# A fused attention and feed-forward step on eight cores: first loads over two queues, the sample's value row from its own copy of the weights, zero-padded queries, and work spread thinner

### What is the reference?

```python
def _project_in(x, w_in, b_f, w_a2, b_a):
    qa, ka, va, fa, qb, kb, vb, rb, alr, ga, gb = jnp.split(x @ w_in, idx, axis=-1)
    lf = jax.nn.log_sigmoid(fa + b_f)
    lg = jax.nn.log_sigmoid(alr @ w_a2 + b_a) / GLA_TAU
    ...
# "fox": 8 heads x 64, softmax(q k / 8 + c_q - c_k) v, c = cumsum(lf), causal; the sample over 8 pages of cache
# "gla": 4 heads, 64 x 128 state:
#   state = exp(lg) * state + k[:, None] * v[None, :];  o = q @ state   (prompt in blocks of 128)
def _merge(x, o_a, o_b, rb, ga, gb, ...):
    ob = rms_norm(o_b) * gla_norm_g * silu(rb)
    mixed = sigmoid(ga) * (o_a @ w_pa) + sigmoid(gb) * (ob @ w_pb)
    return _layer_norm(ALPHA * x + mixed @ w_o, g, b)
def _ffn(x, w_gate, w_up, w_down, g, b):
    return _layer_norm(ALPHA * x + (silu(x @ w_gate) * (x @ w_up)) @ w_down, g, b)
```

### What does the change do?

The second x tile (k = 1) is loaded in three parts, with its own part of the weights, by ScalarE's queue, while SyncE's queue issues the first; one idle product of TensorE moves from ahead of k = 0 to between k = 0 and k = 1. The `vb` products of the last tile are gone: GpSimd's queue loads the vb weights a second time (8 tiles of 256 KB), VectorE sums weights times the sample's x into one tile, and the product with a matrix of ones, which broadcast the row before, now also sums it. The gla queries `qe` stand in 128 rows with zeros in the other head's half, where before 64 rows were used. In the head loop, ScalarE's eight cache copies go in bursts of 3, 3, 2 and not 4, 4, behind the small pieces of the sample; the gla norm moves one head on; a part of the gates moves behind the pieces. At the end the eight sums of the sample stand one by one between the down products of b and c. Semaphores are merged, and a table says which buffer each weight load uses. The core of the diff:

```diff
-    return k + CH
+    return CH * min(k + 1, PARTED) + max(k + 1 - PARTED, 0)
...
+RAW_OF = [0, 1] * 6 + [2, 3, 0, 1, 2, 0, 1, 0, 1, 0]
...
-GLA_NORM = 5
-HELD = [MINE, LAST]
+GLA_NORM = 6
 TURNS = [("kb", t) for t in TOKENS] + [("v0", t) for t in TOKENS] + [("run", 0), ("late", 0)] \
-    + [("vb0", t) for t in HELD] + [("vb1", t) for t in HELD] + [("v1", t) for t in TOKENS] + PANELS[:10] + [("qB", 0)]
+    + [("vb0", MINE), ("vb1", MINE)] + [("v1", t) for t in TOKENS] + PANELS[:10] + [("qB", 0)]
...
-IDLE_START = 9
+IDLE_START, IDLE_MORE = 8, 1
...
-SL_AT, SPLIT_V = 32, [3, 4]
+SL_AT = 32
+SPLIT_V = {3: range(0, 3), 4: range(3, 6), 5: range(6, 8)}
...
+        vbw = nc.alloc_sbuf_tensor_at("vbw", [P, 2, GV], F32, offset=top[0] - size([P, 2, GV]))
...
+        qe = put("qe", [P, GH, P])
+        enb = nc.alloc_sbuf_tensor_at("enb", [P, 2, P], F32, offset=ALR + 2 * size([P, 2, P]))
...
             for c in range(CH):
                 part = slice(CW * c, CW * c + CW)
-                sp.dma_start(xs[0][:, part], xsrc[:, 0, part]).then_inc(sem(f"x_first{c}"), 16)
+                sp.dma_start(xs[0][:, part], xsrc[:, 0, part]).then_inc(sem(f"x_part{c}"), 16)
                 if c == 0:
-                    sp.dma_start(raw[0][:, 0:first], IN["w_all0"][0][:, 0:first]).then_inc(sem("w_first"), 16)
-            sp.dma_start(raw[0][:, first:whole], IN["w_all0"][0][:, first:whole]).then_inc(sem("w_raw0"), 16)
-            inputs(1)
-            sp.wait_ge(sem("x_first2"), 16)
+                    sp.dma_start(raw[0][:, 0:first], IN["w_all0"][0][:, 0:first]).then_inc(sem("w_first0"), 16)
+            sp.dma_start(raw[0][:, 2 * first:whole], IN["w_all0"][0][:, 2 * first:whole]).then_inc(sem("w_raw0"), 16)
+            sp.wait_ge(sem("x_part2"), 16)
             inputs(2)
             sp.wait_ge(sem("w_raw0"), 16)
             weights_half(1)
...
-            for i in range(2):
-                add_late(f"vb{i}", vbs[0:LROWS, 1, 2 * P * i:2 * P * i + 2 * P])
+            pool.wait_ge(sem("suffix_full"), 5)
+            for k in range(KT):
+                if k > 1:
+                    pool.wait_ge(sem("vb_summed"), k - 1)
+                pool.dma_start(vbw[:, k % 2, :], IN["w_vb"][k]).then_inc(sem(f"vbw_loaded{k % 2}"), 16)
...
-            for h in range(SPLIT_V[0]):
-                add_halves(h)
-            for n in range(len(SPLIT_V)):
-                for p in range(NPAGE // 2 * n, NPAGE // 2 * n + NPAGE // 2):
+            for h in range(FH):
+                for p in SPLIT_V.get(h, []):
                     pool.wait_ge(sem("vc_high"), p + 1)
                     pool.tensor_tensor(vcl[:, p, :], vc[:, p, :], f(vch[:, p, :]), ALU.subtract)\
                         .then_inc(sem("vc_low"), 1)
                     pool.wait_ge(sem("vc_low"), p + 1)
-                add_halves(SPLIT_V[n])
-            for h in range(SPLIT_V[-1] + 1, FH):
                 add_halves(h)
...
+            def idle_work(times):
+                for n in range(times):
+                    last = mm(psum[:, 7, :], idle[:, 0:P], idle[:, :], start=True, stop=True)
+                last.then_inc(sem("idle_done"), 1)
+            def first_keys(k):
                 high, low = parts(U_K0)
                 for c in range(CH):
                     for n_pass, (w, x) in enumerate([(high, xh), (low, xh), (high, xl)]):
                         if c == 0 and n_pass < 2:
-                            pe.wait_ge(sem(f"w_first_{('high', 'low')[n_pass]}"), 1)
+                            pe.wait_ge(sem(f"w_first_{('high', 'low')[n_pass]}"), k + 1)
                         if n_pass != 1:
-                            pe.wait_ge(sem("x_low" if n_pass else "x_high"), c + 1)
+                            pe.wait_ge(sem("x_low" if n_pass else "x_high"), CH * k + c + 1)
                         for p in range(2):
-                            mm(psum[:, 3 * p + c, 0:CW], w[:, 0, P * p:P * p + P], x[:, 0, CW * c:CW * c + CW],
-                               start=(n_pass == 0), stop=False)
+                            mm(psum[:, 3 * p + c, 0:CW], w[:, k, P * p:P * p + P], x[:, k, CW * c:CW * c + CW],
+                               start=(k == 0 and n_pass == 0), stop=False)
...
-                    if u == U_K0 and k == 0:
-                        first_keys()
+                    if u == U_K0 and k < PARTED:
+                        if k == 1:
+                            idle_work(IDLE_MORE)
+                        first_keys(k)
                         continue
...
-                token_major(U_VB0 + i, f"vb{i}", HELD)
+                token_major(U_VB0 + i, f"vb{i}", [MINE])
...
-            pe.wait_ge(sem("late_added"), 5)
-            mm(psum[:, 5, :], ones[0:1, :], vbs[0:1, 1, :], start=True, stop=True).then_inc(sem("vB_full"), 1)
...
+            pe.wait_ge(sem("vb_summed"), KT)
+            mm(psum[:, 5, :], ones, vbs[:, 1, :], start=True, stop=True).then_inc(sem("vB_full"), 1)
...
-                rows = slice(GDK * (h % 2), GDK * (h % 2) + GDK)
-                last = mm(psum[:, 3 + h % 2, P * (h // 2):P * (h // 2) + P], ke[rows, h // 2, :], qe[rows, h // 2, :],
+                last = mm(psum[:, 3 + h % 2, P * (h // 2):P * (h // 2) + P], ke[:, h // 2, :], qe[:, h, :],
...
-                last = mm(out, st[rows, h // 2, :], qe[rows, h // 2, :], start=False, stop=True)
+                last = mm(out, st[:, h // 2, :], qe[:, h, :], start=False, stop=True)
...
-            def down(v, halves=(0, 1)):
+            def down(v, halves=(0, 1), between=lambda: None):
                 pe.wait_ge(sem("h_low"), v + 1)
                 pe.wait_ge(sem("wd_low"), v + 1)
                 high, low = wd[v % PAIRED]
                 for i in halves:
                     out, cols = psum[:, Y_BANKS[i], :], slice(FD * i, FD * i + FD)
                     mm(out, hh[:, v % PAIRED, :], high[:, cols], start=False, stop=False)
+                    between()
                     mm(out, hh[:, v % PAIRED, :], low[:, cols], start=False, stop=False)
+                    between()
                     last = mm(out, hl[:, v % PAIRED, :], high[:, cols], start=False, stop=(v == UT - 1))
                     if v == UT - 1:
                         last.then_inc(sem("y_full"), 1)
+                    between()
                 if v < UT - PAIRED:
...
-            down(b, (0,))
-            out = out_bank()
+            sample_out = out_bank()
+            sums = iter(range(KT))
+            def sample_sum():
+                for k in itertools.islice(sums, 1):
+                    ins = mm(sample_out[:, k:k + 1], acc[:, P * k:P * k + P], ones[:, 0:1], start=True, stop=True)
+                    if k == KT - 1:
+                        full(ins)
             pe.wait_ge(sem("summed"), UT)
-            for k in range(KT):
-                last = mm(out[:, k:k + 1], acc[:, P * k:P * k + P], ones[:, 0:1], start=True, stop=True)
-            full(last)
-            down(b, (1,))
+            down(b, (0, 1), sample_sum)
+            down(c, (0,), sample_sum)
             out = out_bank()
             pe.wait_ge(sem("sample_rows"), 1)
             full(mm(out[:, 0:KT], ones, zs[:, :], start=True, stop=True))
-            down(c, (0,))
             down(d, (0,))
...
+            act.dma_start(raw[0][:, first:2 * first], IN["w_all0"][0][:, first:2 * first]).then_inc(sem("w_first1"), 16)
+            for c in range(CH):
+                part = slice(CW * c, CW * c + CW)
+                act.dma_start(xs[1][:, part], IN["xT"].rearrange("(k p) n -> p k n", p=P)[:, 1, part])\
+                    .then_inc(sem(f"x_part{CH + c}"), 16)
             act.preload_act_table_set(LOGS)
...
+            for k in range(PARTED):
+                act.wait_ge(sem(f"w_first{k}"), 16)
+                cols = slice(first * k, first * k + first)
+                do(wh0[:, cols], raw[0][:, cols], ACT.Copy).then_inc(sem("w_first_high"), 1)
+                for c in range(CH):
+                    part = slice(CW * c, CW * c + CW)
+                    act.wait_ge(sem(f"x_part{CH * k + c}"), 16)
+                    do(xh[:, k, part], xs[k][:, part], ACT.Copy).then_inc(sem("x_high"), 1)
+            for k in range(PARTED, KT):
...
+                if h == GLA_NORM:
+                    act.wait_ge(sem("turn_read"), READ["gss1", 0])
+                    act.preload_act_table_set(LOGS)
+                    step(do(grs[:, :, :], grs[:, :, :], ACT.Ln, scale=1.0 / GDV, bias=eps[:, 0:1]))
+                    do(grs[:, :, :], grs[:, :, :], ACT.Exp, scale=-0.5).then_inc(sem("grs_ready"), 1)
+                    act.preload_act_table_set(EXPS)
...
-                if h in SPLIT_V:
-                    act.wait_ge(sem("ss_ready"), 1)
-                    act.wait_ge(sem("vc_loaded"), 16 * NPAGE)
-                    n = SPLIT_V.index(h)
-                    for p in range(NPAGE // 2 * n, NPAGE // 2 * n + NPAGE // 2):
-                        do(vch[:, p, :], vc[:, p, :], ACT.Copy).then_inc(sem("vc_high"), 1)
...
```

(113 more changed lines are left out.)

34 lines of the change are left out of this document (13 added, 21 removed).

### What does the profiler show before the change?

How to read it: one execution, slowest core, us unless ns; L and a number is a source line. 1 busy time by engine, 2 the same in 40 slices (tenths; PEclk the granted TensorE clock), 3 DMA queues, 4 the chain that set the end, 5 groups by cost and what they waited for, 6 DMA issues and landing times.

```text
span 429.5 us, 8016 instructions; the slowest of 8 cores (426.0 to 429.5 us)
## 1 busy us (share of the span) xinstructions
PE 417.6 (97%) x3268; PEld 393.4 (92%) x3268; DVE 231.5 (54%) x364; ACT 173.8 (40%) x341; POOL 64.9 (15%) x69
## 2 busy tenths in 40 slices
PE   6999999999999999999999999999999999999994
PEld 3999999998999999988999887899999999999993
DVE  3655002892443550022678997673678655666555
ACT  3635117553344531116654776210473323322240
POOL 0001320034000023342850480000000000000000
PEclk9899999999999999999999999999999999999998
DMA  8896000203322548399999443349939999999501
GB/s 202 268 273 171 13 3 3 74 26 99 98 99 98 169 124 228 108 322 328 342 324 296 148 147 100 100 132 298 339 116 274 306 348 344 329 300 344 206 2 49
DMA packets 25030, 81.05 MB, mean 189 GB/s; under 512 B 3880, under 2 KB 5569, under 8 KB 24866
## 3 DMA queue, kind: packets, MB, share of 16 engines
q1 hardware_dynamic: 23122, 75.45, 55.5%
q0 software_dynamic: 1872, 5.10, 3.7%
HBM read 79.13 MB, written 1.40 MB: 188 GB/s over the span
## 4 chain that ended last, share of the span: by engine, by line
PE 92%; ACT 4%; DMA 2%; issue 1%; DVE 1%; SPq 0%; DVEq 0%
PE psum L784 32%; PE psum L615 10%; PE psum L638 6%; PE psum L640 6%; PE psum L639 6%; PE psum L1070 3%; PE psum L1072 2%; PE psum L1071 2%; PE psum L873 2%; PE psum L990 2%; DMA xs<-xT 2%; PE psum L995 2%; PE psum L735 2%; PE psum L734 2%; PE psum L736 2%; PE psum L820 1%
## 5 line engine op out<-in xcount | busy, mean ns | idle before, releaser
L638 PE MATMUL psum<-wh,xh 128*128 128x256 f32 (+1 forms) x208 | 59.5, 286 | 0.0
L639 PE MATMUL psum<-wl,xh 128*128 128x256 f32 (+1 forms) x208 | 59.1, 284 | 0.0
L640 PE MATMUL psum<-wh,xl 128*128 128x256 f32 (+1 forms) x208 | 59.0, 284 | 0.0
L784 PEld LDWEIGHTS psum<-x,far 128*128 128x128 f32 x464 | 53.1, 191 | 0.5
L784 PE MATMUL psum<-x,far 128*128 128x129 f32 x464 | 53.4, 274 | 0.0
L1530 DVE TENSOR_TENSOR wl<-raw,wh 128x1024 fp32r<-128x1024 f32 (+1 forms) x20 | 24.4, 1232 | 28.2 <-ACT wh L1127 28.0
L638 PEld LDWEIGHTS psum<-wh,xh 128*128 128x128 f32 x208 | 39.2, 189 | 0.1
L639 PEld LDWEIGHTS psum<-wl,xh 128*128 128x128 f32 x208 | 39.2, 189 | 0.0
L640 PEld LDWEIGHTS psum<-wh,xl 128*128 128x128 f32 x208 | 39.2, 189 | 0.0
L784 PE MATMUL psum<-xown,far 128*128 128x129 f32 x288 | 35.4, 277 | 0.5 <-ACT mrow L1142 0.4
L784 PEld LDWEIGHTS psum<-xown,far 128*128 128x128 f32 x288 | 33.4, 191 | 1.7 <-ACT mrow L1142 0.7
(11 more groups left out here) (379 smaller groups left out, 901.3 us busy)
## 6 DMA issues: line engine op xcount, KB each, us to landing
far<-w_ffn SPq DMA_DIRECT2D x33, 512.0 KB, 14.6
raw<-w_all SPq DMA_DIRECT2D x19, 512.0 KB, 4.7
far<-w_own SPq DMA_DIRECT2D x18, 512.0 KB, 18.4
far<-w_down SPq DMA_DIRECT2D x17, 512.0 KB, 15.8
near<-w_ffn SPq DMA_DIRECT2D x11, 512.0 KB, 10.8
near<-w_own SPq DMA_DIRECT2D x8, 512.0 KB, 16.9
xs<-xT SPq DMA_DIRECT2D x7, 522.0 KB, 5.3
far<-w_merge SPq DMA_DIRECT2D x6, 512.0 KB, 13.5
```

Source lines behind the costliest of these rows:

```text
L638: mm(out, xh[:, k, cols_of(t)], high[:, k, :], start=(k == 0), stop=False)
L639: mm(out, xh[:, k, cols_of(t)], low[:, k, :], start=False, stop=False)
L640: last = mm(out, xl[:, k, cols_of(t)], high[:, k, :], start=False, stop=(k == KT - 1))
L784: ins = mm(out, w[:, k, :], x[:, k, :], start=(k == 0), stop=(k == w.shape[1] - 1))
```

### What were the times without the change?

| | before |
|---|---|
| time, median of 3 | 431.42 us |
| profiled execution | 431.29 us, span 429.5 us (core 2, the slowest) |
| TensorE busy (PE) | 417.6 us, 97% |
| VectorE (DVE), ScalarE (ACT), GpSimd (POOL) busy | 231.5, 173.8, 64.9 us |
| chain that ended last | PE 92%, ACT 4%, DMA 2%, issue 1%, DVE 1% |
| DMA moved | 81.05 MB |

### Did it help?

Change in run time: -1.1%.

The changed kernel takes 427.09 us (median of 5 runs, 426.41 to 428.29), the kernel before beside it 432.0 us: a ratio of 0.9887, 95% interval 0.986 to 0.9914. It is 4.9 us faster; 8.2 us were forecast.

The account below looks back on a forecast made before the run. TensorE was taken to bound the kernel, busy 417.6 of 429.5 us. Terms 2.8 + 3.8 + 0.8 + 0.8 = 8.2 us, padded queries 0, gave 431.4 - 8.2 = 423.2 us, range 420.0 to 426.8 us.

Parts of the forecast that it names:

- the start: First x tiles: loading k = 1 over ScalarE's queue recovers 2.8 us of 4.7 us TensorE idle and lowered-clock time.
- the vb products: Last vb tile: two blocks of 16 products leave TensorE's path, replaced on VectorE and GpSimd's queue; 3.8 us gained.
- the end: Sample's one-column sums: spreading them keeps the clock up, less about 0.7 us for an earlier wait; net 0.8 us gained.
- the head loop: Head loop: shorter bursts close most of 1.1 us of idle TensorE; 0.8 us gained.
- The padded queries: Gla queries: padding leaves the number of products the same; 0 us.
- strongest way to the other side: VectorE's eight extra sums and weight waits delay its low parts; TensorE waits, its clock falls, eating 8 us: 433 us.

### Why the direction was right and the size was not

**The outcome and its main cause.** The kernel got faster by 4.9 us, and the largest part of that is TensorE's 32 products for a tile of which one row was wanted, which are gone. With these products put back the kernel took 431.39 us against 427.09 us; by their ratios to the kernel before (0.9968 and 0.9887) that is 3.5 us, and their stretch took 124.59 us against 121.82 us. The forecast of 8.2 us was too high mostly by one term: the start was to give 2.8 us and costs about 1.5 us, a miss of 4.3 us. Other misses went both ways. By the mean of the eight cores the start, the vb products and the end were put 6.8 us too high together, and the head loop, the gla output and small stretches that no term named 3.0 us too low; that the total missed by no more than 3.3 us is in part luck, as misses of opposite sign cancelled.

**The start: the step that failed.** TensorE lost 4.7 us behind the first x tile before (2.95 us idle for the second tile, k = 1, then 1.7 us to a lowered clock). The prediction took 2.8 us of it as recoverable by loading k = 1 over ScalarE's queue. It assumed that the later tiles would come about as early as before. It had also read that x tile 3 was ready only 1.8 us before its use, which by the same assumption would have bounded the gain, and took a figure between that and 4.7 us. The later tiles came later. Two things were overlooked.
- The loads that ScalarE's queue issues don't come on top; they share the same engines with the first tile. The first weights reached ScalarE at 6.38 us and not 4.55 us (mean of eight cores), and the first product started at 7.32 us and not 5.53 us. With the same loads behind the first tile on one queue the weights were there at 4.30 us. The Trainium skill (DMA: Bandwidth & Descriptors, Issuing engines are not separate DMA queues) states that loads issued by different engines run on the same 16 DMA engines and interleave, and that issuing on several saves only the sequencer's time; the trace agrees, the first weights being 1.8 us later with two queues.
- SyncE's waits hang on what lands first. It issues the next weights and x tile 3 only after the weights of k = 2 and 3 have landed, and with k = 1's bytes beside or ahead of them that was at 10.08 us and not 8.44 us. Tile 3 came at 18.09 us and not 15.95 us, and TensorE waited for it. With the loads on one queue and that wait in place the key product ended at 35.24 us; with the wait removed, nothing else changed, at 32.69 us. With two queues, removing only the wait ahead of tile 2 moved tile 2 by 1.1 us and left tile 3 late (18.21 us); the other wait was not removed there, so how much of the 1.5 us is the wait and how much the shared engines stays open.

The stretch is bound by when the later tiles land: in six kernels the key product ended 15.7 to 16.6 us after tile 3 was there. In no kernel run here did multiplying k = 1 earlier bring the end of the key product clearly below that of the old start (32.32 and 32.82 us in two executions; at best 32.69 us). The 4.7 us that TensorE seemed to lose there was mostly slack in front of later tiles. The time of the kernel with the old start alone, 426.38 us, has a ratio interval that overlaps the changed kernel's; the cost of 1.5 us rests on the traces: 33.80, 33.90 and 34.52 us in three executions with two queues.

**The vb products: 3.8 us forecast, 2.8 us measured in the stage.** The mechanism was right: two blocks of 16 products left TensorE's path, and putting them back lengthened the stage by 2.8 us. The first block gives its 1.9 us. The second gives 0.9 us, because VectorE has not yet split the weights behind it: the slowest core waits 1.0 us for their low parts, and the chain of waits there leads over ScalarE's copy to the weights' load. The products that left had also been cover for that load. The prediction had named such a wait as its strongest way to the other side; it came, but small (0.60 us of idle TensorE on the mean of eight cores, 0.00 us with the products put back), and the clock did not fall with it. The 512 KB weight loads around these blocks took 4.6 us on the mean beside the second copy's 2 MB and 4.0 us without it; that they are later for that reason is argued and was not tried.

**The head loop: 0.8 us forecast, 1.9 us measured.** Before, TensorE stood idle for 1.15 us in the loop, and shorter bursts of ScalarE's copies were to close most of it. The idle time is 0.06 us now, but it was not the whole price of the pauses. It is counted from the end of a product, which the trace puts 0.27 us behind its start, while products in a row start 0.11 us apart, so each pause costs 0.16 us more than its idle time. Here is one of the two long ones (core 2, before): the last of nine products started at 243.47 us, by the 1.15 us of the first row less 0.27 us, and the next 0.73 us after it.

```profile
242.59 1.15 PE L864 MATMUL psum<-consts,probs 128*128 128x128 f32 x9
244.20 2.05 PE L784 MATMUL psum<-xown,near 128*128 128x129 f32 x16 [0.46 <-ACT ssT L1142]
```

Four such pauses, the same on every core, cost 1.75 us from start to start with 1.1 us of idle time, and all four are gone. Which part of the change closed which was not tried apart.

**The padded queries: 0 forecast, 1.2 us measured in the gla output.** The gla queries stand in 128 rows with zeros where 64 were used. The prediction said that the number of products stays the same, and took equal number for equal time. A 64-row product between 128-row ones started 0.21 us after the one before, at full clock, and the 128-row one in its place 0.11 us after. With the 64 rows put back the stage took 2.69 us again, against 1.53 us. The Trainium skill (TensorEngine Tiling (Array Packing), Key Properties) states that changing the tiling mode drains TensorE; the trace agrees so far as that the cost is at each change from 64 to 128 rows and back (the weight loads behind a change start only when those before it have ended, those without one overlap), and not in the 64-row products: eight of them in a row, the scores of the gla heads, took 0.44 us from first to last start and 0.78 us when padded.

**The end: a gain of 0.8 us forecast, a loss of 0.9 us on the mean of the cores.** The sample's eight one-column sums were to stand one by one between the last down projections, to keep the clock up. There are two errors in that. The half clock behind the bunched sums was read on one core, the slowest, and taken as the rule; before the change two of eight cores had it, and the other six went from the last feed-forward product to the last down product in 7.5 us. And the spread sums save nothing by themselves: a 512-column product and the sum's two small ones take 0.45 us from one start to the next, the same as apart. All eight cores take 8.8 us now, 1.3 us more than a core at full clock before. The wait for the last sum, now ahead of all of the down projection b and not in its middle, costs 0.6 us of that, about the 0.7 us that the prediction had put down for it; it leaves TensorE idle for 0.7 us. The other 0.6 us was in no term: the two products for the sample's norm now wait for their input, 0.26 and 0.37 us. The slowest core had the half clock before, so its own end stage went only from 9.05 to 8.84 us: the kernel's time, which is that of the slowest core, shows less of this loss than the mean.

### What carries over to other kernels?

When loads bound a start, an idle consumer is not a gain waiting: look up the slack of every later tile, and what each wait of the issuing queue hangs on, before loads are moved; a wait that paces issues must be looked at anew whenever bytes are put ahead of what it waits for. A clock drop seen on the slowest core must be counted on all cores before it is priced. Price a pause of TensorE from start to start, not by its idle time. And a wait moved ahead of work that doesn't need it costs every core, here 0.6 us, whether or not the clock would have dropped.

### What did the runs show that was not expected?

- Alternating 64-row and 128-row float32 products of 128 columns halves TensorE's rate at full granted clock: 0.21 us a product against 0.11 us with zeros padded to 128 rows; 2.69 us against 1.53 us from the start of the first to the start of the fourteenth of 16 products.
- Loads from a second issuing queue delayed the first queue's first 128 KB by 1.8 us. With them the engines' share fell to 0.20 and 0.47 (9 to 10 and 10 to 11 us, mean of eight cores; 0.77 and 0.89 before) around the waits for landed bytes, although loads bound this stretch.
- The half clock at the end hit two of eight cores in the trace before, two with the sums bunched again, none in the changed kernel's trace, and with spread sums in five other kernels two of eight, one of eight and three times none. Where it came, spread sums took 10.9 us and bunched ones 8.8 to 9.05 us; where it didn't, 8.8 us and 7.4 to 7.5 us.
